# A two-layer conv/attention trunk on eight cores: packed constants, an earlier weight stream, and hT written by two engines

**Profiler page.** One profiled execution on the slowest core, in us unless ns is written; L12 is line 12 of the kernel. 1 busy time (PEld: TensorE's weight loads), 2 busy tenths in 40 slices (PEclk: granted clock), 3 DMA queues, 4 the chain that ended last, 5 costly groups with the idle time before them and its releaser, 6 DMA issues.

```text
span 1947.3 us, 30295 instructions; the slowest of 8 cores (1935.5 to 1947.3 us)
## 1 busy us (share of the span) xinstructions
PE 1845.7 (95%) x12000; PEld 934.9 (48%) x12224; DVE 969.3 (50%) x1884; ACT 814.4 (42%) x1575; POOL 192.7 (10%) x410
## 2 busy tenths in 40 slices
PE   1899999899999999999999999999999999999998
PEld 1444444444444444444555454555455554554443
DVE  0466656433333333311675545755477546775432
ACT  3444554322322223244454354655545536443411
POOL 2002112101111110001010110000200002000100
PEclk8999999999999999999999899999999999999999
DMA  9967999956767679458579798433675347542841
GB/s 167 205 139 148 238 187 199 198 145 141 119 130 142 118 171 218 109 200 169 115 156 148 193 277 212 163 104 137 234 254 174 136 150 258 182 138 93 292 168 70
DMA packets 79044, 330.84 MB, mean 170 GB/s; under 512 B 8500, under 2 KB 8502, under 8 KB 60984
## 3 DMA queue, kind: packets, MB, share of 16 engines
q1 hardware_dynamic: 54440, 235.05, 36.2%
q0 software_dynamic: 24464, 93.85, 31.0%
HBM read 384.97 MB, written 63.44 MB: 230 GB/s over the span
## 4 chain that ended last, share of the span: by engine, by line
PE 86%; DMA 7%; DVE 2%; ACT 2%; issue 2%; POOL 0%; SPq 0%; another core or an unknown queue 0%; DVEq 0%; ACTq 0%; POOLq 0%
PE ps L779 48%; PE ps L813 23%; PE ps L858 4%; PE ps L834 4%; PE ps L870 3%; DMA slot<-wunits 2%; PE ps L885 2%; DMA x<-x 2%; DMA x<-xe 1%; PE ps L772 1%; DMA x<-xa 1%; DMA x<-wunits 1%; ACT hT L972 1%; PE ps L741 1%; PE ps L860 1%
## 5 line engine op out<-in xcount | busy, mean ns | idle before, releaser
L779 PE MATMUL ps<-hT,slot 128*128 128x512 bf16 x4366 | 1004.5, 382 | 33.7 <-DMA slot<-wunits 9.6
L779 PEld LDWEIGHTS ps<-hT,slot 128*128 128x128 bf16 x4512 | 426.8, 98 | 523.6 <-issue 36.0
L813 PE MATMUL ps<-slot,act 128*128 128x512 bf16 x1783 | 412.1, 383 | 7.3 <-DVE tres L1211 2.1
L1030 ACT ACTIVATE P<-z,stats 128x640 bf16<-128x640 f32 x256 | 212.0, 828 | 336.2 <-DVE stats L1241 276.8
L813 PEld LDWEIGHTS ps<-slot,act 128*128 128x128 bf16 x1840 | 176.0, 99 | 207.8 <-issue 10.5
L1012 ACT ACTIVATE th<-ps 128x512 f32<-128x512 f32 x198 | 116.7, 589 | 294.6 <-PE ps L779 283.7
L1211 DVE TENSOR_TENSOR tres<-ps,G 128x512 f32<-128x512 f32 x144 | 99.4, 691 | 274.1 <-ACT junk L1002 240.7
L1164 DVE SCALAR_TENSOR_TENSOR th<-th,ps 128x512 f32<-128x512 f32 x198 | 135.6, 685 | 194.1 <-ACT th L1012 193.8
L1241 DVE CUSTOM_DVE_ANT_0 z<-ps,bias 128x640 f32<-128x640 f32 x256 | 209.0, 817 | 40.0 <-PE ps L858 22.1
L1249 DVE COPY PT<-ps 128x640 bf16<-128x640 bf16 x256 | 124.5, 486 | 118.3 <-PE ps L870 117.9
L1002 ACT ACTIVATE junk<-ps 128x512 bf16<-128x512 f32 x144 | 85.8, 596 | 232.2 <-PE ps L813 227.6
(11 more groups left out here) (81 smaller groups left out, 1167.5 us busy)
## 6 DMA issues: line engine op xcount, KB each, us to landing
slot<-wbf SPq DMA_DIRECT2D x96, 1024.0 KB, 7.4
x<-x SPq DMA_DIRECT2D x139, 512.0 KB, 5.7
slot<-wunits POOLq DMA_DIRECT2D x44, 1024.0 KB, 17.7
wbf<-wlater POOLq DMA_DIRECT2D x23, 1024.0 KB, 15.3
bias<-bias_t SPq DMA_DIRECT2D x64, 320.0 KB, 4.8
x<-xa SPq DMA_DIRECT2D x28, 512.0 KB, 10.1
x<-wunits POOLq DMA_DIRECT2D x24, 512.0 KB, 8.0
slot<-wunits POOLq DMA_DIRECT2D x12, 768.0 KB, 42.0
```

Source lines behind the costliest of these rows:

```text
L779: ins = e.matmul(ps[:, bank, :], lhsT=W[:, kc, c0:c0 + 128], rhs=hT[:, kc, :], start=(kc == 0), stop=(kc == KC - 1))
L813: ins = e.matmul(ps[:, bank, :], lhsT=lhsT, rhs=W[:, j - j0, :], start=(j == 0), stop=(j == last - 1))
L1030: e.activation(out=self.P[:, i % 3, :], in_=self.z[:, i % 2, :], func=AF.Exp, bias=self.st(96 + i % 3), scale=-1.0, accum_out=self.st(104 ...
```

**Starting point.**

- median of 3 runs: 1959.69 us (1946.52, 1959.69 and 2065.5)
- the profiled execution: 1949.11 us, span 1947.3 us, core 0
- spans of the cores: 1935.5 to 1947.3 us
- TensorE busy: 1845.7 us, 95% of the span
- VectorE, ScalarE, GpSimd busy: 50%, 42%, 10%
- chain that ended last: TensorE 86%, DMA 7%, VectorE 2%, ScalarE 2%
- DMA: 330.84 MB moved, mean 170 GB/s

**Computes.**

```python
def reference(x, c, ada_w, ada_b, norm_gains, conv_w_in, conv_w, conv_w_out,
              attn_w_qkv, attn_rel_bias, attn_w_out, ffn_w_gate_up, ffn_w_down):
    # x (2, 8192, 1024) f32; 16 heads of 64; chunks of 64 tokens, 8 left chunks; D_FF 2816
    c_act = jax.nn.silu(c)
    for i in range(2):
        sh_m, sc_m, g_m, sh_f, sc_f, g_f = jnp.split(c_act @ ada_w[i] + ada_b[i], 6, axis=-1)
        h = modulate(rms_norm(x, norm_gains[i, 0]), sh_m, sc_m)      # h * (1 + scale) + shift
        if i % 2 == 0:
            h = short_conv_mixer(h, conv_w_in[0], conv_w[0], conv_w_out[0])   # gate_b * conv3(gate_c * v)
        else:
            h = chunked_rel_attention(h, attn_w_qkv[0], attn_rel_bias[0], attn_w_out[0])
        x = x + g_m[:, None, :] * rms_norm(h, norm_gains[i, 1])
        h = modulate(rms_norm(x, norm_gains[i, 2]), sh_f, sc_f)
        h = swiglu(h, ffn_w_gate_up[i], ffn_w_down[i])
        x = x + g_f[:, None, :] * rms_norm(h, norm_gains[i, 3])
    return x
```

**Change tried.** Six small inputs become one, `small`, loaded by one transfer. The first weight load waits for that transfer and no longer for the second block of x; the ninth and later blocks of x (key `2 * NB`) wait for a product late in the first tile. Ten units of layer 0 (`gu` from the eighth pair on, and `down`) are laid out in pieces of 1024 f32 with guards between, so that they load in smaller packets. In six stages of `ffn0` tile 4 and layer 1 VectorE writes the odd steps of `hT`. Each product waits for the block of `hT` that it reads and not for the last block.

```diff
+BY_VECTOR = (("attn", 1), ("ffn0", 4), ("ffn1", 1), ("ffn1", 2), ("ffn1", 3), ("ffn1", 4))
-UNITS = ADA + FIRST
+LATER = SECOND + [name for name in FIRST if name[0] == "down" or name[0] == "gu" and name[2] >= 7]
+UNITS = [name for name in ADA + FIRST if name not in LATER]
...
+def by_vector(st, i):
+    return st in BY_VECTOR and i % 2 == 1
...
+    def hT_made(self, st, kc):
+        return (self.hT_by_dve if by_vector(st, kc // 2) else self.hT_done), (st, kc)
...
         def hT_mm(key, W, c0, main, hT, st):
             bank = bank_of(key, main)
             for kc in range(KC):
+                w.wait_ge(*self.hT_made(st, kc))
                 ins = e.matmul(ps[:, bank, :], lhsT=W[:, kc, c0:c0 + 128], rhs=hT[:, kc, :], start=(kc == 0), stop=(kc == KC - 1))
...
         def gu(item, main):
             kind, st, j = item
-            w.wait_ge(self.hT_done, (st, KC - 1))
...
+        def tr(item):                                            # VectorE
+            _, st, i = item
+            L, sub = LAYER_SUB[st[0]]
+            w.wait_ge(mm, item)
+            for v in range(2):
+                w.wait_ge(self.ab_done, ("ada", L, 3 * sub + v, (2 * i + 1) * PARTS[L] // KC))
+            w.wait_ge(mm, HT_BEFORE[st])
+            for kc in (2 * i, 2 * i + 1):
+                e.tensor_scalar(out=self.hT[:, kc, :], in0=self.psb(bank[item])[:, kc % 2 * 512:kc % 2 * 512 + 512], scalar1=self.AB[:, L, sub, 0, kc:kc + 1],
+                                scalar2=self.AB[:, L, sub, 1, kc:kc + 1], op0=ALU.mult, op1=ALU.add).then_inc(
+                    self.hT_by_dve.sem, self.hT_by_dve.add((st, kc)))
...
             if key == LOADS.key[0]:
-                w.wait_ge(self.x_in[BLOCKS.of("pre", ("conv", 0), 1)], ("pre", ("conv", 0), 1))
+                w.wait_ge(self.consts, "all")
...
+            if name in LATER:
+                e.dma_start(out=pieces(to), in_=self.wlater[LATER.index(name), :, 0:nk * width // PIECE, 0:PIECE]).then_inc(
+                    self.w_cast[s].sem, self.w_cast[s].add(key))
+                return
...
             if key == BLOCKS.key[NB]:
                 w.wait_ge(self.mm, ("ada", 0, 0, 1))
+            if key == BLOCKS.key[2 * NB]:
+                w.wait_ge(self.mm, ("c", 0, 6, 2))
...
-        for out, src in ((self.c_sb[:], self.cvec), (self.ident[:], self.idbf), (self.cmask_sb[:], self.cmask), (self.cw[:], self.conv_wT),
-                         (self.bT[:], self.ada_bT), (self.gT[:], self.gainsT)):
-            e.dma_start(out=out, in_=src).then_inc(self.consts.sem, self.consts.add("all"))
+        e.dma_start(out=self.small_sb, in_=self.small).then_inc(self.consts.sem, self.consts.add("all"))
```

More of the change, by code:

```diff
@@ L311, with last_users @@
 assert len(AT) == len(ORDER)
+def last_users():
+    before, taken = {}, None
+    for item in ORDER:
+        if item[0] == "tr" and item[2] == 0 and taken:
+            before[item[1]] = taken
+        if item[0] in ("u", "v", "k", "q"):
+            taken = item
+        elif item[0] == "cin":
+            taken = ("c", item[1], item[2], 0) if item[1] else ("cp", item[2])
+    return before
+HT_BEFORE = last_users()
+def by_vector(st, i):
+    return st in BY_VECTOR and i % 2 == 1
 def units_of(item):
@@ L513, in declare @@
         self.xa = self.dram_in("xa", [2 + N_TOK, D])
-        self.cvec = self.dram_in("cvec", [128, KC])
+        self.small = self.dram_in("small", [128, 272])
         self.wunits = self.dram_in("wunits", [len(UNITS), 128, KC * 512])
[L516 to L519, removed]
+        self.wlater = self.dram_in("wlater", [len(LATER), 128, 4, PIECE + GUARD])
         self.bias_t = self.dram_in("bias_t", [NH, 128, 640])
         self.hmask = self.dram_in("hmask", [2, 512], BF16)
-        self.cmask = self.dram_in("cmask", [128, 1])
-        self.idbf = self.dram_in("idbf", [128, 128], BF16)
         self.out = nc.dram_tensor("out", [N_OUT, D], F32, kind="ExternalOutput").ap()
@@ L566, in declare @@
         self.col = sb("col", [128, 4], F32)
-        self.bT = sb("bT", [128, 2, 48], F32)
-        self.gT = sb("gT", [128, 2, 4, KC], F32)
+        small = sb("small_sb", [128, 272], F32)
+        self.small_sb = small[:]
+        self.bT = small[:, 0:96].rearrange("p (l c) -> p l c", c=48)
+        self.gT = small[:, 96:160].rearrange("p (l g c) -> p l g c", g=4, c=KC)
+        self.cw = small[:, 160:184].rearrange("p (c k) -> p c k", k=3)
+        self.c_sb = small[:, 184:192]
+        self.ident = small[:, 192:256].bitcast(BF16)
+        self.cmask_sb = small[:, 256:257]
         self.gcol = sb("gcol", [128, 4, KC], F32)
@@ L571, in declare @@
         self.stats = sb("stats", [128, 160], F32)
-        self.ident = sb("ident", [128, 128], BF16)
-        self.c_sb = sb("c_sb", [128, KC], F32)
         self.c_th = sb("c_th", [128, KC], F32)
@@ L576, in declare @@
         self.half = sb("half", [128, 1], F32)[:]
-        self.cmask_sb = sb("cmask_sb", [128, 1], F32)
-        self.cw = sb("cw", [128, KC, 3], F32)
         self.carry = sb("carry", [128, KC, 2], F32)
@@ L605, in signals @@
         self.hT_done = c("hT_done")
+        self.hT_by_dve = c("hT_by_dve")
         self.v_copied = c("v_copied")
@@ L678, in drained @@
         if kind == "tr":
-            return [(self.hT_done, (key[1], 2 * key[2] + 1))]
+            return [self.hT_made(key[1], 2 * key[2] + 1)]
         if kind == "pre":
@@ L774, in tr, with hT_mm @@
             ins.then_inc(mm.sem, mm.add(item))
-        def hT_mm(key, W, c0, main, hT):
+        def hT_mm(key, W, c0, main, hT, st):
             bank = bank_of(key, main)
             for kc in range(KC):
+                w.wait_ge(*self.hT_made(st, kc))
                 ins = e.matmul(ps[:, bank, :], lhsT=W[:, kc, c0:c0 + 128], rhs=hT[:, kc, :], start=(kc == 0), stop=(kc == KC - 1))
@@ L783, in cin @@
             _, t, fc = item
-            w.wait_ge(self.hT_done, (("conv", t), KC - 1))
             W = unit(("cin", fc), item)
             for g in (2, 1, 0):
-                hT_mm(("c", t, fc, g), W, g * 128, main, self.hT_of(("conv", t)))
+                hT_mm(("c", t, fc, g), W, g * 128, main, self.hT_of(("conv", t)), ("conv", t))
             if t == 0:
@@ L817, in gu @@
             kind, st, j = item
-            w.wait_ge(self.hT_done, (st, KC - 1))
             W = unit(("gu", LAYER_SUB[st[0]][0], j // 2), item)
-            hT_mm(item, W, (j % 2) * 128 + (256 if kind == "u" else 0), main, self.hT)
+            hT_mm(item, W, (j % 2) * 128 + (256 if kind == "u" else 0), main, self.hT, st)
         def kq(item, main):
             kind, t, fc = item
-            w.wait_ge(self.hT_done, (("attn", t), KC - 1))
             W = unit((kind, fc // 4), item)
-            hT_mm(item, W, (fc % 4) * 128, main, self.hT)
+            hT_mm(item, W, (fc % 4) * 128, main, self.hT, ("attn", t))
         def v(item, main):
             _, t, b, n = item
-            w.wait_ge(self.hT_done, (("attn", t), KC - 1))
             W = unit(("v", n), item)
@@ L833, in v @@
             for kc in range(KC):
+                w.wait_ge(*self.hT_made(("attn", t), kc))
                 ins = e.matmul(ps[:, bank, :], lhsT=self.hT[:, kc, b * 128:(b + 1) * 128], rhs=W[:, kc, :], start=(kc == 0), stop=(kc == KC - 1))
@@ L967, in tr @@
                 w.wait_ge(self.ab_done, ("ada", L, 3 * sub + v, (2 * i + 1) * PARTS[L] // KC))
-            if st in hT_before and st != ("conv", 1):
-                w.wait_ge(mm, hT_before[st])
+            if by_vector(st, i):
+                return
+            if st in HT_BEFORE and st != ("conv", 1):
+                w.wait_ge(mm, HT_BEFORE[st])
             for kk in range(2):
@@ L1038, in act_program @@
         junk = [None]
-        tr_before, hT_before = {}, {}
-        turned, taken = None, None
+        tr_before = {}
+        turned = None
         for item in ORDER:
@@ L1045, in act_program @@
                 turned = item
[L1046 to L1051, removed]
         w.wait_ge(self.consts, "all")
@@ L1089, in pre @@
                                 scalar2=self.AB[:, 0, 0, 1, kc:kc + 1], op0=ALU.mult, op1=ALU.add).then_inc(self.hpre_done.sem, self.hpre_done.add(kc))
+        def tr(item):
[4 more added lines that the diff above has]
+                w.wait_ge(self.ab_done, ("ada", L, 3 * sub + v, (2 * i + 1) * PARTS[L] // KC))
+            w.wait_ge(mm, HT_BEFORE[st])
+            for kc in (2 * i, 2 * i + 1):
+                e.tensor_scalar(out=self.hT[:, kc, :], in0=self.psb(bank[item])[:, kc % 2 * 512:kc % 2 * 512 + 512], scalar1=self.AB[:, L, sub, 0, kc:kc + 1],
+                                scalar2=self.AB[:, L, sub, 1, kc:kc + 1], op0=ALU.mult, op1=ALU.add).then_inc(
+                    self.hT_by_dve.sem, self.hT_by_dve.add((st, kc)))
         def turned(item):
@@ L1288, in dve_program @@
                 gates(item)
+            elif kind == "tr" and by_vector(item[1], item[2]):
+                tr(item)
             elif kind == "cin":
@@ L1553, in _weight_units @@
```

(18 more changed lines are left out.)

**After the run.** The changed kernel took 1941.4 us (median of 17 repeats, 1939.24 to 2000.93) against 1961.84 us for the kernel before, repeated on the same chips. The profiled execution took 1942.92 us with a span of 1941.1 us on core 1; TensorE is busy for 1855.1 us of it.

What follows compares the result with a forecast made beforehand. The prediction took TensorE, busy 95% of 1947.3 us, as the bound. It summed 8 us (start) and 6 us (layer 1) to 14 us off 1949.11 us, about 1935 us, and put the likeliest at 1938 us, range 1926 to 1956 us.

Steps and rivals of the forecast that it cites:

- the hT term: Layer 1: two engines writing hT and waiting by block remove about 6 us of TensorE's waits.
- The start: Kernel start: earlier weights bring the first product 5 us forward, x held back saves about 3 us; together 8 us.
- The small packets: Ten late weight units of layer 0: they move transfers for which TensorE doesn't wait, counted as zero.
- The feared reversal: At the start: early weight loads starve x, the first product slips 10 us past 50.19 us, ending near 1964 us.

Runs made afterwards that it cites:

- the hT part alone: The kernel before with hT written by two engines in six stages and products waiting for it block by block; ratio 0.9936, profiled 1934.28 us.
- the start's changes: Run alone: the changed kernel with large packets, ScalarE alone writing hT and products waiting for its last block; ratio to the kernel before 1.0010 (0.9972 to 1.0048).

**Why the sum came out right, and which of its steps did not.**

The main cause of the gain is that products of layer 1 wait for hT block by block. That change alone, with ScalarE still writing all of hT, took the median core from 1936.5 to 1925.8 us, 10.7 us; with VectorE writing half as well it was 12.3 us (1939.5 to 1927.2 us). The whole change moved the median core by 7.3 us (1939.5 to 1932.2) and the slowest core, which is the time, by 15.3 us on average (1955.5 to 1940.2); with the hT part alone the slowest core moved by 10.1 us (to 1945.4). Most of the rest comes with the small packets: with everything but them the slowest core stood at 1947.0 us. On one chip the hT part and the start's changes gained 12.3 and 2.4 us on the median core, and both together 14.6 us (1939.5 to 1924.9), so these two add up; the small packets then take 7.3 us of it back.

**The size of the hT term was wrong.** The prediction added up waits (8.9 us of products, 1.7 us of transposes) and took some 6 us of them. It left out what a wait does to the products after it. In the kernel before, on the slowest core, TensorE stood 3.79 us at the first turn of layer 1 to a new hT, and then (stretch, length, TensorE busy, products, granted clock, DMA share, GB/s):

```profile
866.00:870.00 4.00, 0.36 (x7) 0.86 0.96 356
870.00:874.00 4.00, 3.85 (x10) 0.50 0.68 287
```

A granted clock of 0.50 is 1.2 of 2.4 GHz: products just after the wait ran at half speed. On core 5 of the kernel before and of the one with the hT part alone, the same 128 products behind the first turn took 29.18 and 27.79 us:

```profile
866.97 29.18 PE L779 MATMUL ps<-hT,slot 128*128 128x512 bf16 x128 [3.41 <-ACT hT L972]
```

```profile
859.48 27.79 PE L805 MATMUL ps<-hT,slot 128*128 128x512 bf16 x128
```

At the other two turns 24 products took 7.81 and 7.75 us before, 7.04 and 5.35 us with the hT part. That is 4.6 us of slow products beside 8.2 us of waits, 12.8 us together, about what the median core gained. Core 5 as a whole ended only 6.8 us earlier (1938.1 to 1931.3 us): with the hT part its granted clock was 0.89 from 1030 to 1095 us, where it had been 1.00. Why it fell there stays open. The Trainium skill, "TensorE: Matmul & The Clock Gate", section "Part 1: The HAM clock gate", says that the idle array is gated to half clock and that activity releases it; the trace agrees, with 0.50 after the 3.79 us wait and 1.00 from 860 to 930 us on the profiled core of the changed kernel, where products follow without it.

**Two engines were not what counted.** The prediction took VectorE's writing and the waiting by block as one gain. VectorE does write a block faster (0.54 us against 0.78 us by ScalarE), but waiting by block already cut the products' waits for hT from 8.1 to 8.9 us, depending on the core, to 2.5 or 2.7 us. By the median cores the second engine adds 12.3 - 10.7 = 1.6 us, but the two gains are from two chips, on which the kernel before itself differs by 3.0 us (1939.5 and 1936.5), so it is not shown that it adds anything.

**The start gained about what was forecast and lost it again.** The prediction counted 8 us for earlier weights and x held back: 5 us for the first product, 3 us of later waits for weights. Between the slowest cores of the two profiles the first product of hT came 5.6 us earlier (44.56 against 50.19 us; by the median core 4.8 us), the later waits fell from 3.1 to 0.9 us, and a wait among the last conv outputs stood at 331.25 instead of 338.79 us, 7.5 us ahead. But at 369 us TensorE waited 14.08 us for a weight unit (the first late adaLN unit, for layer 1's scales, shifts and gates). By the median core the changed kernel came out of it 3.8 us behind the kernel before (369.8 against 366.0 us), and 7.8 us behind at the first transposes of attention. Even without that wait little of the 8 us reached the end: with the start's changes alone the median core gained 2.4 us (1939.5 to 1937.1) and the slowest core nothing (1955.5 and 1955.9). The step that failed is to call time won at the start time won at the end, without asking which transfer ends last in the next stretch, in which the DMA engines are 97 to 98% busy (215 to 380 us in both kernels).

**The small packets were not worth zero; they are the reason for that wait.** The prediction said that TensorE doesn't wait for what they move. With the same kernel but large packets, the wait for the unit fell from between 11.9 and 14.8 us to at most 1.9 us, and the median core from 1932.2 to 1924.9 us, 7.3 us. In the kernel before, small packets alone brought waits of 10.9 to 16.2 us on every core and cost the median core 11.2 us. From 320 to 368 us the packets of the weight queue shrank from 6.6 to 2.1 KB and its share of the DMA engines fell from 84% to 69% (82% with all of the change but the packets). The units of 1 MB took 52.4 us to land instead of 35.3 us, and the adaLN unit queued behind them 49.6 us instead of 38.4 us. The Trainium skill, "DMA: Bandwidth & Descriptors", section "Queues, rings and completion order", says that each engine goes round the queues with work packet by packet; the trace agrees in its direction: the queue with the smaller packets got less. On resuming after that wait, 16 products took 6.30 us where 3.61 us is their length at full clock, and some cores wait up to 5 us more near 769 us.

**Yet the packets help the time that counts.** With large packets SyncE waits about 20 us for a store of x to land before it goes on to its next load, and on some core this happens once more, so that the last loads of x of the conv stage go out 20 us late. In the profiles of all the kernels, five cores ran late by waits for x, all with large packets; these five, and no other of 64, had two such waits of over 19 us each. On such a core of the kernel with large packets TensorE waited 21.2 us for VectorE and the core ended at 1945.3 us, when six others ended by 1926.6 us. Such cores, over 12 us above the median core, were 19 of 64 with large packets and 2 of 128 with small ones. So the slowest core, on average, is 1940.2 us with small packets and 1947.0 us with large ones, though the typical core is 7.3 us worse. The profile of the kernel before had no late core, and neither had a second one. That its repeats near 1960 us are this event is therefore argued and not shown: it rests on its spans (21 cores of 168 late) and on a late core seen in a kernel with its loads and packets unchanged, with 17.7 us of waits for x.

**The feared reversal didn't come.** The prediction's way to a slower kernel was x starved by the early weights. x did come later: the first transposes moved from 25.09 to 30.19 us. But the first product of hT was still held by a weight (4.81 us), so that cost nothing there.

The forecast of 14 us therefore met a ratio worth 14.1 us (0.0072 of 1961.84 us), and 1938 us met 1941.4 us, by luck, through errors that offset: hT was worth twice its term, the start by itself 2.4 of its 8 us on the median core, and the packets added a wait to every core while they took the late core away. The two 14 us are not the same thing either. The forecast's come off the profiled 1949.11 us, an execution with no late core, and the profiled execution of the changed kernel, 1942.92 us, is only 6.2 us below it. The ratio counts late cores: 10 of its 14 executions of the kernel before lie above 1950 us, and none of its 16 of the changed kernel.

**What to carry to other kernels.**

Wait for the piece that an instruction reads, not for the whole tile: here steps of 0.3 to 0.8 us left TensorE's clock at 1.00, where one wait of 3.8 us also slowed the products after it. Here time won ahead of a stretch with the DMA engines 97% busy was mostly lost in it, to the transfers that ended last there; look for them before adding such a gain. When the slowest of eight cores is the time, read the spans of all cores over several runs: a change can make the typical core worse and the time better.

**What the runs showed that was not expected.**

With the weights in smaller packets 15 points or more of the DMA engines' time went from one queue to the other (84.3% to 69.1%, 17.5% to 35.6%). And one core in eight of the kernel before ended over 12 us late (21 of 168) without any difference in its program. On the late cores that were profiled, in kernels with the same large packets, SyncE had waited once more for a store of x that had not landed.
